# adaLN products with the condition as a 32-column stationary operand, and w_ada streamed through four column strips

## The edit

The condition becomes the stationary operand: 128 rows by 32 columns, of which two hold data and 30 are zero. A stage is now 128 rows of w_ada by 2048 columns, also 1 MB, and w_ada is the moving operand: four matmuls of 512 columns for each stage, each writing another quarter of the partitions of one PSUM bank, accumulated over eight stages. Six such wide tiles take the same 48 stages: 8 ahead, 24 in the loop, 16 beside the convolution. The result has the channels along the row, so for each wide tile ScalarE copies the bank to SBUF (`ada_evict`), TensorE transposes it in four blocks (`ada_turn`), and VectorE adds the bias (`modulation`). The last wide tile ends beside the convolution's last step and holds the third gate, so that gate's rows and copies (`gate_rows(2)`, `gate_copies(2)`) move from ahead of the convolution to behind it.

```diff
-ADA_STAGES = 2 * 6 * D // 256
-ADA_FIRST = 8
+ADA_TILES = 4
+ADA_COLS = 512
+ADA_WIDE = ADA_TILES * ADA_COLS
+ADA_STAGES = 2 * 6 * D // ADA_WIDE * KD
+ADA_FIRST = KD
...
-ADA_LAST = 3 * 4
+ADA_LAST = 2 * KD
...
+        def wide_done(before, after):
+            return [a // KD - 1 for a in range(before + 1, after + 1) if a % KD == 0]
...
+            def ada_evict(w, stage):
+                act.wait_ge(stage_used, stage + 1)
+                if w >= 1:
+                    act.wait_ge(ada_turned, w)
+                act.activation(ada_rows, ps[:, MODB, :], ACT.Copy).then_inc(ada_out, 1)
...
                 act.wait_ge(hs_squared, it + 1)
+                for w in wide_done(ada_through(it - 1) if it else ADA_FIRST, ada_through(it)):
+                    ada_evict(w, ada_stage(w * KD + KD - 1))
...
             norm_turn(2)
-            gate_copies(2)
...
+            gate_copies(2)
             norm_turn(3)
...
-            def modulation(hv):
...
+            def modulation(w):
+                dve.wait_ge(ada_turned, w + 1)
+                chunks = slice(w * 2 * KD, (w + 1) * 2 * KD)
+                src = ps[:, MISC, :].rearrange("p (c j r) -> p c j r", c=4, j=ADA_TILES)[:, :, :, 0:G]
...
             def ada(a, n):
                 w = arrived(n)
-                hv = a // 2
-                if a % 2 == 0 and hv >= 2:
-                    pe.wait_ge(mod_ready, hv - 1)
-                    if hv == ADA_FIRST // 2 + 1:
-                        pe.wait_ge(cols_ready, 1)
-                for j in range(2):
-                    c = (2 * (a % 2) + j) * P
-                    for k in range(KD):
-
-                        ins = pe.matmul(ps[:, MODB + hv % 2, c:c + P], w[:, k * 256 + j * P:k * 256 + (j + 1) * P],
-                                        silu_c[:, k * G:(k + 1) * G].unsqueeze(2).to_broadcast([P, G, P // G]), start=(k == 0), stop=(k == KD - 1))
+                k = a % KD
+                if k == 0 and a >= KD:
+                    pe.wait_ge(ada_out, a // KD)
+                for j in range(ADA_TILES):
+                    ins = pe.matmul(ps[32 * j:32 * j + 32, MODB, :], silu_c[:, k, :],
+                                    w[:, j * ADA_COLS:(j + 1) * ADA_COLS], start=(k == 0), stop=(k == KD - 1))
                 ins.then_inc(stage_used, 1)
 
+            def ada_turn(w):
+                pe.wait_ge(ada_out, w + 1)
+                if w == 1:
+                    pe.wait_ge(cols_ready, 1)
+                if w >= 2:
+                    pe.wait_ge(mod_ready, w)
+                for c in range(4):
+                    ins = pe.transpose(ps[:, MISC, c * P:(c + 1) * P], ada_rows[:, c * P:(c + 1) * P], ident)
+                ins.then_inc(ada_turned, 1)
...
-            norm_turn(0)
+            turn(0)
+            ada_turn(0)
+            turned_out(0)
...
                     front_step(it + 1)
+                if it >= 1:
+                    for w in wide_done(ada_through(it - 2) if it > 1 else ADA_FIRST, ada_through(it - 1)):
+                        ada_turn(w)
                 while a < ada_through(it):
                     ada(a, ada_stage(a))
                     a += 1
                 turn_head(it)
+            for w in wide_done(ada_through(ITS - 2), ADA_FIRST + ADA_MID):
+                ada_turn(w)
...
-            gate_rows(2)
             norm_turn(2)
-            pe.wait_ge(gateb_ready, 12)
...
             square_sum(N_PW1 - 1)
+            gate_rows(2)
             down(z, ST_PW2, N_PW2, zs_ready)
+            pe.wait_ge(gateb_ready, 12)
             gate_rows(3)
```

More of the change, by code:

```diff
@@ L153, in mlstm_conformer_kernel @@
         wr = sb("wr", P, KD, EXPERTS)
-        silu_c = sb("silu_c", P, KD * G)
+        silu_c = sb("silu_c", P, KD, 32)
         ce = sb("ce", P, KD * G)
@@ L206, in mlstm_conformer_kernel @@
         rt = xn[0:ROWS, :, :].rearrange("p g d -> p (g d)").rearrange("p (n g t) -> p n g t", g=G, t=P)
-        pad = gate_b[:, 0:2 * 2 * G * (P + A_TAPS - 1)].rearrange("p (b j g t) -> p b j g t", b=2, j=2, g=G)
+        ada_rows = gate_b[:, 0:ADA_COLS]
+        pad = gate_b[:, ADA_COLS:ADA_COLS + 2 * 2 * G * (P + A_TAPS - 1)].rearrange("p (b j g t) -> p b j g t", b=2, j=2, g=G)
         at[0] = 0
@@ L287, in mlstm_conformer_kernel @@
         stage_used = sem("stage_used")
-        cond_exp, cond_ready = sem("cond_exp"), sem("cond_ready")
+        cond_exp, cond_ready, silu_zero = sem("cond_exp"), sem("cond_ready"), sem("silu_zero")
         dve_chain, act_chain = sem("dve_chain"), sem("act_chain")
@@ L292, in mlstm_conformer_kernel @@
         hT0_ready, hT1_ready = sem("hT0_ready"), sem("hT1_ready")
-        mod_ready = sem("mod_ready")
+        mod_ready, ada_out, ada_turned = sem("mod_ready"), sem("ada_out"), sem("ada_turned")
         gates_psum, gate_raw, gate_abs, gate_ln = sem("gates_psum"), sem("gate_raw"), sem("gate_abs"), sem("gate_ln")
@@ L398, in _ @@
         def _(pool):
+            pool.memset(silu_c[:, :, :], 0.0).then_inc(silu_zero, 1)
             pool.memset(vaug[:, :, :, DV:DVA], 1.0).then_inc(memsets, 1)
@@ L440, in norm_turn, with turn_out @@
                 act.activation(xn[:, 0, :], x[:, 0, :], ACT.Copy, scale=rstd[:, 0:1]).then_inc(xn0_ready, 1)
+                turn_out(q)
+            def turn_out(q):
                 for b in range(2):
@@ L443, in norm_turn @@
                     if b == 0:
-                        act.wait_ge(mod_ready, 2 * (3 * q + 2))
+                        act.wait_ge(mod_ready, (3 * q + 1) // 2 + 1)
                     for i in range(4):
@@ L456, in gate_copies @@
                                    ACT.Copy).then_inc(gateb_ready, 1)
+            def ada_evict(w, stage):
[3 more added lines that the diff above has]
+                act.activation(ada_rows, ps[:, MODB, :], ACT.Copy).then_inc(ada_out, 1)
             act.wait_ge(cst_in, 16)
-            norm_turn(0)
+            square_sum(0)
+            act.activation(xn[:, 0, :], x[:, 0, :], ACT.Copy, scale=rstd[:, 0:1]).then_inc(xn0_ready, 1)
+            ada_evict(0, ada_stage(ADA_FIRST - 1))
+            turn_out(0)
             act.wait_ge(late_in, 48)
@@ L583, in _ @@
                     act.activation(sqb[:, (s - 1) % 2, :], cv[:, s - 1, :], ACT.Square).then_inc(sq_ready, 1)
+                for w in wide_done(ada_beside(s - 1), ada_beside(s)):
+                    ada_evict(w, ada_stage(w * KD + KD - 1))
             act.wait_ge(cv_ready, N_PW1)
@@ L685, in _ @@
             link(dve.reciprocal(ce[:, :], cd[:, :]))
-            TT(silu_c[:, :], vec[:, V_COND:V_COND + KD * G], ce[:, :], ALU.mult).then_inc(cond_ready, 1)
+            dve.wait_ge(silu_zero, 1)
+            TT(silu_c[:, :, 0:G], vec[:, V_COND:V_COND + KD * G].rearrange("p (k g) -> p k g", g=G),
+               ce[:, :].rearrange("p (k g) -> p k g", g=G), ALU.mult).then_inc(cond_ready, 1)
             dve.wait_ge(x_in_s, 16)
@@ L689, in _ @@
             TT(x[:, 1, :], x[:, 1, :], gate[:, 1, :], ALU.add).then_inc(x_ready, 1)
-            def modulation(hv):
[L693 to L702, removed]
+            def modulation(w):
+                dve.wait_ge(ada_turned, w + 1)
+                chunks = slice(w * 2 * KD, (w + 1) * 2 * KD)
+                src = ps[:, MISC, :].rearrange("p (c j r) -> p c j r", c=4, j=ADA_TILES)[:, :, :, 0:G]
+                bias = vec[:, V_ADA + w * 2 * KD:V_ADA + (w + 1) * 2 * KD].rearrange("p (j c) -> p c j", c=4)
+                out = mod[:, :, :, :].rearrange("p v k g -> p (v k) g")[:, chunks, :]
+                ins = TT(out.rearrange("p (j c) g -> p c j g", c=4), src,
+                         bias.unsqueeze(3).to_broadcast([P, 4, ADA_TILES, G]), ALU.add)
+                v = next((v for v in (2 * w, 2 * w + 1) if v % 3 == 1), None)
+                if v is None:
+                    ins.then_inc(mod_ready, 1)
+                else:
+                    link(ins)
                     q = v // 3
-                    link(TT(mod[:, v, ks, :], src, bias, ALU.add))
                     gain = V_NMIX + (q // 2) * KD if q % 2 == 0 else V_NFFN + (q // 2) * KD
[L706 to L709, removed]
+                    STT(scl[:, q, :, :], mod[:, v, :, :], 1.0, vec[:, gain:gain + KD].unsqueeze(2).to_broadcast([P, KD, G]),
+                        ALU.add, ALU.mult).then_inc(mod_ready, 1)
             def square_sum(q):
@@ L729, in norm_turn @@
                     if q == 0 and b == 0:
-                        dve.wait_ge(mod_ready, 4)
+                        dve.wait_ge(mod_ready, 1)
                     for i in range(4):
@@ L736, in _ @@
             norm(0)
-            for hv in range(ADA_FIRST // 2):
-                modulation(hv)
+            modulation(0)
             norm_turn(0)
@@ L816, in _ @@
             masked(0)
-            made = ADA_FIRST // 2
             for it in range(ITS):
@@ L838, in _ @@
                     out_gate(it - 1)
-                    while 2 * (made + 1) <= ada_through(it - 1):
-                        modulation(made)
-                        made += 1
```

(46 more changed lines are left out.)

## What the kernel has to compute

```
silu_c = jax.nn.silu(cond)
for i in range(DEPTH):                        # DEPTH = 2, D_MODEL = 1024
    mod = (silu_c @ w_ada[i] + b_ada[i]).reshape(cond.shape[0], 6, D_MODEL)
    sh1, sc1, g1, sh2, sc2, g2 = [mod[:, s, None, :] for s in range(6)]
    h = rmsnorm(x, norm_mix[i]) * (1 + sc1) + sh1
    y = mlstm_mixer(h, ...) if i % 2 == 0 else conv_mixer(h, ...)
    x = x + g1 * y
    h = rmsnorm(x, norm_ffn[i]) * (1 + sc2) + sh2
    y = swiglu(h, ...) if i % 2 == 0 else moe_ffn(h, ...)
    x = x + g2 * y
```

## The kernel as it stood

| | us |
|---|---|
| median of 3 runs | 2070.28 (2068.14 to 2071.19) |
| the profiled execution, its span | 2068.8 |
| TensorE busy, matmul / weight load | 1971.1 (95%) / 1654.1 (80%) |
| VectorE busy | 1494.9 (72%) |
| ScalarE busy | 1029.1 (50%) |
| adaLN matmuls (line 1128), 1536 records | 180.1 |
| the chain that ended last: TensorE / VectorE / ScalarE | 86% / 10% / 2% |
| of that chain, adaLN matmuls (line 1128) | 2.7% |

### One profiled run, no edit

How to read it: one execution, slowest core, us unless ns; L and a number is a source line. 1 busy time by engine, 2 the same in 40 slices (tenths; PEclk the granted TensorE clock), 3 DMA queues, 4 the chain that set the end, 5 groups by cost and what they waited for, 6 DMA issues and landing times.

```text
span 2068.8 us, 27618 instructions
## 1 busy us (share of the span) xinstructions
PE 1971.1 (95%) x10206; PEld 1654.1 (80%) x10206; DVE 1494.9 (72%) x1974; ACT 1029.1 (50%) x978; POOL 9.1 (0%) x18
## 2 busy tenths in 40 slices
PE   7999998989999899679999999999999999999997
PEld 6888888748999789367888878888787888878885
DVE  1610355325555679559989899898989989899897
ACT  1210111114333210137777777777777777777774
POOL 0000000000000000000000000000000000000000
PEclk9999999999999989879999999999999999999999
DMA  8344455552554335429989899899999989999991
GB/s 365 132 153 146 167 201 197 159 210 106 190 188 179 123 143 204 156 90 346 368 348 351 349 343 377 342 348 352 343 360 347 362 346 349 354 342 371 350 346 57
DMA packets 56818, 546.14 MB, mean 264 GB/s; under 512 B 6580, under 2 KB 6708, under 8 KB 9012
## 3 DMA queue, kind: packets, MB, share of 16 engines
q1 hardware_dynamic: 54144, 539.13, 69.3%
q10 hardware_dynamic: 1972, 4.04, 0.5%
q0 software_dynamic: 640, 2.11, 0.3%
HBM read 542.09 MB, written 3.15 MB: 264 GB/s over the span
## 4 chain that ended last, share of the span: by engine, by line
PE 86%; DVE 10%; ACT 2%; issue 1%; DMA 1%; SPq 0%; DVEq 0%; ACTq 0%
PE ps L1274 21%; PE ps L1276 21%; PE ps L1275 21%; PE ps L1171 5%; DVE work L936 4%; PE ps L1257 4%; PE ps L1128 3%; PE ps L1168 3%; PE ps L1368 2%; PE ps L1378 1%; PE ps L1416 1%; DMA ring<-mix 1%; PE ps L1224 1%; PE ps L1192 1%; PE ps L1326 0%
## 5 line engine op out<-in xcount | busy, mean ns | idle before, releaser
L1075 DVE TENSOR_TENSOR w_lo<-ring,w_hi 128x1536 fp32r<-128x1536 f32 x504 | 875.8, 1756 | 83.3 <-ACT w_hi L639 81.0
L639 ACT ACTIVATE w_hi<-ring 128x1536 fp32r<-128x1536 f32 x504 | 753.4, 1495 | 257.1 <-PE ps L1276 252.0
L1274 PE MATMUL ps<-w_hi,hg 128*128 128x512 f32 x1008 | 409.9, 407 | 4.7 <-DVE w_lo L1075 4.7
L1276 PE MATMUL ps<-w_hi,hg 128*128 128x512 f32 x1008 | 393.9, 391 | 0.0
L1275 PE MATMUL ps<-w_lo,hg 128*128 128x512 f32 x1008 | 393.4, 390 | 0.0
L1274 PE MATMUL ps<-w_hi,hid 128*128 128x512 f32 x616 | 244.6, 397 | 0.0
L1275 PE MATMUL ps<-w_lo,hid 128*128 128x512 f32 x616 | 240.2, 390 | 0.0
L1276 PE MATMUL ps<-w_hi,hid 128*128 128x512 f32 x616 | 240.1, 390 | 0.0
L1274 PEld LDWEIGHTS ps<-w_hi,hg 128*128 128x128 f32 x1008 | 189.8, 188 | 47.9 <-issue 6.5
L1275 PEld LDWEIGHTS ps<-w_lo,hg 128*128 128x128 f32 x1008 | 189.8, 188 | 43.3 <-issue 6.5
L1276 PEld LDWEIGHTS ps<-w_hi,hg 128*128 128x128 f32 x1008 | 189.6, 188 | 40.4
(11 more groups left out here) (233 smaller groups left out, 1925.4 us busy)
## 6 DMA issues: line engine op xcount, KB each, us to landing
ring<-moe SPq DMA_DIRECT2D x252, 1536.0 KB, 8.3
ring<-mix SPq DMA_DIRECT2D x92, 1024.0 KB, 4.8
ring<-ff SPq DMA_DIRECT2D x28, 1536.0 KB, 6.5
work<-c POOLq DMA_DIRECT2D x8, 257.0 KB, 3.4
c_out<-work ACTq DMA_DIRECT2D x8, 257.0 KB, 2.6
x<-x_in SPq DMA_DIRECT2D x1, 1024.0 KB, 8.9
y_out<-xn ACTq DMA_DIRECT2D x2, 512.0 KB, 2.7
gate_b<-pos SPq DMA_DIRECT2D x1, 512.0 KB, 9.7
```

The costliest lines, as they stand in the source:

```text
L639: act.activation(w_hi[:, s % W_BUFS, :], ring[:, sl, s % 2 * CUT * ROW:(s % 2 + 1) * CUT * ROW], ACT.Copy).then_inc(hi_ready, 1)
L1075: TT(w_lo[:, s % W_BUFS, :], ring[:, slot(ST_MOE + s // 2), s % 2 * CUT * ROW:(s % 2 + 1) * CUT * ROW], w_hi[:, s % W_BUFS, :].bitcast(f32 ...
L1274: pe.matmul(out, a_hi, b_hi, start=start, stop=False)
L1276: return pe.matmul(out, a_lo, b_hi, start=False, stop=stop)
```

## A guess before measuring

It took TensorE to pace most of the span (expert layers), and a TensorE-VectorE-ScalarE chain of waits the loop; 9.6 us of gains against 16 us of clock cost gave net 6 us more: 2076 us, range 2056 to 2098.

## Timing with the edit

The kernel now needs 0.53% more time.

The kernel takes 2081.6 us (median; 2080.28 to 2083.15) against 2070.18 us before. The ratio is 1.0053, 95% interval 1.0039 to 1.0066: slower by about 11 us. The profiled execution spans 2079.9 us, 11.1 more than the one before.

A forecast was written before the change was run, and what follows sets the result against it.

The forecast's parts named there:

- where the change acts: First stages, mLSTM loop and convolution; expert layers untouched, and cheaper products giving nothing in the convolution, where VectorE paces.
- the clock would turn the gain into a loss: Whole kernel: 9.6 us of gains against 16 us lost to TensorE's lower clock in the loop, net 6 us more.
- how the strips overlap: In a stage's products: pairs overlap, 1.7 us a stage; 3.4 if strips take turns, 0.9 if all four run together.
- the clock's cost in the loop: mLSTM loop: numerator and score matmuls at clock 0.71 take 1.16 us more an iteration, 18.5 in sixteen; 16 us taken.
- the gain from even iterations: mLSTM loop: even iterations carry one stage instead of two, over four pairs, saving 5.6 us.
- the start: First stages: the last four leave TensorE as bound, the loads then bound, saving 4 us of 14.57.
- the third gate: Ahead of the convolution: the third gate's copies, 2.0 us, move behind it and are saved there.
- The strongest way to the other side: mLSTM loop: clock stays at 1.00, the 16 us cost vanishes, kernel takes 2060.7 us; no separate chance given.

## Review

### Why the prediction was right in its direction and too small

**The main cause, shown.** The mLSTM loop goes round TensorE, VectorE and ScalarE, and TensorE has to wait for the other two in every iteration. The old adaLN products filled those waits and so held its clock at 2.4 GHz. The new ones take 1.92 us for two stages instead of 7.41, TensorE stands idle 4 to 6 us an iteration, and the granted clock falls to 0.50. The numerators, which follow the wait (only the turning back of the head comes between) and for which everything waits, then run at 1.2 GHz, with 635 ns a record instead of 380. The loop went from 170.15 to 191.39 us at a mean granted clock of 0.75 instead of 0.98. With zero products filled into the waits, and the rest of the change in place, the mean clock was 0.98 again, the loop 165.1 us and the kernel 2057.45 us. With the old kernel's loop products cut to a quarter and nothing else, the clock was 0.74, the loop 191.56 us and the kernel 2092.12 us (the kernel before took 2073.06 us beside these two).

**Right: where the change acts, and that the clock would turn the gain into a loss.** I had expected 2076 us: 9.6 us of gains against 16 us for the clock. The order of the two was right, and the time of 2081.6 us lay within the range of 2056 to 2098. Some of this is luck: I had given slower a chance of 0.44 and faster 0.36, so the direction was little better than an even call, and the total came this close because two errors offset each other. The loop and the first gate's rows lost 28.5 us to the clock (26.3 and 2.2) instead of 16, and behind the loop 7.3 us came back, where I had put only the 2.0 us of the third gate's copies.

**Wrong in size: how the strips overlap.** Each of the four products of a stage goes to its own strip of 32 columns of the array. I had taken 1.7 us for a stage, on the reasoning that the two records of one product share a strip, so that only neighbours overlap. The trace shows two stages, sixteen records, done in 1.92 us: all four strips run together. That leaves waits of 4.45 and 5.92 us, where I had reckoned with some 4.
The Trainium skill, "TensorE: Matmul & The Clock Gate", Part 3 (packing small matmuls), gives 2.38 times for three column tiles that run at once; four here cut a stage from some 3.4 us (an estimate: eight records at 0.43 us, one after the other) to 0.96, about 3.5 times.

**Wrong in size: the clock's cost in the loop.** I had spread the low clock over the block of numerators and scores: 2.83 us at a mean of 0.71 is 1.16 us more an iteration, and I took 16 us for the loop. The mean over a stretch was the wrong figure. The low clock is not spread: it falls on the start of a block, where the numerators are (0.50 from 291.0 to 294.5 us), and is over before the adaLN products (0.99 from 294.5 to 297.2). The block measures 4.50 us instead of 2.83, and 1.67 us in each of 16 iterations would be 26.7 us. The run with filled waits measures the same thing directly: 191.4 less 165.1 is 26.3 us. The clock also lengthened the first gate's rows, from 4.70 us at 1.00 to 6.86 at 0.67; with the waits filled they took 4.70 again.
The Trainium skill, the same page, section "Loop structure matters more than you think", says that TensorE goes cold, at 4/8 of its clock, where each matmul waits long for a DMA; the trace agrees for waits for VectorE (0.50 from 291.0 to 294.5 us, after the idle stretch to 288 us).

**Right: the gain from even iterations.** Before, four of the pairs of iterations took 22.0 us, for an even iteration that carried two stages, and the others 20.6. I had put 5.6 us on the even ones carrying one stage now. The loop with the clock held is 5.0 us shorter than before, with the evictions and transposes in it, and its pairs behind the first take 20.5 us.

**About right: the start.** I had taken 4 us from the first stages, which the loads bound once the products are short; the first products behind them begin at 38.10 us instead of 43.14.

**Partly wrong: the third gate.** I had taken 2.0 us for moving its copies away from ahead of the convolution. Only 0.7 us came back there, since VectorE's half of the norm then ended last. I had not foreseen that the gate's rows, in their new place just ahead of the second output projection, would be followed by that projection at the full clock: 27.48 us, where it took 30.17 before. It measured 27.48 us with the waits filled as well, and 29.46 us in the old kernel with its loop products cut, where the rows are in their old place. That the rows are what raises the clock there was not tried by itself. About 2 us more came from the fourth gate's rows (4.93 us against 6.97); with the waits filled and the same order of work they took 6.96 us, so this part is no steady gain of the change; it is luck as far as the runs show. From the start of the output projection to the end the changed kernel made up 7.3 us in all, so the 18.4 us that the loop (21.2 more), the first gate's rows (2.2 more) and the start (5.0 less) had left became 11.1.

**The strongest way to the other side** was a clock that stays up in the loop, at 2060.7 us. It did not happen by itself; when the zero products brought it about, the time was 2057.45 us.

### What to carry to other kernels

Before you make an engine's work shorter off the critical path, ask what that work did for the engine's clock: in a loop where TensorE waits for others, work that nobody waits for can be what keeps the work that everybody waits for at 2.4 GHz. Price it at the place where the clock is low, not by its mean over a stretch, and look whether the matmuls on the chain are among the first after the wait. If they are, cheap zero products in the wait can give back more than the change lost (here some 24 us, 2081.6 to 2057.45, for 624 more records; the change alone had lost 11).

### What the runs showed of the hardware

Four column strips of 32 columns ran side by side in float32, each product still being two records: two stages, sixteen records, in 1.92 us, where one record of 512 columns on the whole array took 0.43 us. Four records one after the other, the share of one strip, would be 1.72 us by that.

Products with weights of zero held the clock as well as real ones: the granted clock in two pairs of iterations was 1.00, with TensorE busy for 36.36 of 41.06 us; in the kernel before it was 1.00 with 38.53 of 42.54.

Going from strips to the whole array and back cost the loop nothing that can be seen: pairs of iterations with strips and zero products took 20.5 us, the shorter pairs before 20.6 us. TensorE still waited 0.4 to 1.0 us for VectorE at the change back to the whole array, and a shorter price would be hidden there.
The Trainium skill, "TensorEngine Tiling (Array Packing)", Key Properties, says that a change of tiling mode drains TensorE; no run here shows a price for it in this loop.

The clock did not follow an idle stretch at once: over 284 to 288 us, all idle, the granted clock of the changed kernel was still 0.97, and the 0.50 came as the work began again. In the longer stretch from 308 to 314 us it was 0.80, so there it fell before the work came.
